# Attention scores in a hybrid decoder step: one 128-row product per part instead of three 64-row products

## The chip, the cores and the metric

The kernel runs on one NeuronCore of a Trainium2 chip. The metric is the device time of one execution in microseconds (us). Engines are named as in the profile: PE (TensorE matmul), PEld (its weight load), DVE (VectorE), ACT (ScalarE), POOL (GpSimd) and SP (SyncE, which here only issues DMAs). Each engine runs its own instructions in order and waits on semaphores for the others.

## The reference

One layer of a decoder step. A projection gives queries, keys, values and gates for two groups of eight heads of 64 channels: "stick-breaking" heads (sb below) and "dilated ALiBi" heads (dl below). The prompt has 1,024 tokens, and there are 64 sample tokens with a cache. What matters here:

```python
q_sb, k_sb, v_sb, g_sb, q_dl, k_dl, v_dl, g_dl = jnp.split(jnp.einsum('btd,de->bte', rmsnorm(x), w_in), ...)
z = einsum('bqhd,bshd->bhqs', q_sb, k_sb) * HEAD_DIM ** -0.5 + bias      # sb scores
log_keep = where(mask, log_sigmoid(-z), 0)                               # then a reversed running sum over keys
a = where(mask, exp(log_sigmoid(z) + log_remain), 0); o = a @ v_sb
s = q_dl @ k_dl * HEAD_DIM ** -0.5 - slope * distance                    # dl: three windows, combined softmax
y = x + rmsnorm(concat(gate(o_sb), gate(o_dl)) @ w_out)
# also returned: the new key and value rows, [token, head * 64 + channel]
```

Everything is float32. The kernel splits each operand into a high part (float32r) and the rest, a low part, and forms a product as high x high + high x low + low x high.

## The kernel before

**Phases and slots.** The heads are taken in pairs: one tile of 128 channels holds head h = 0 in partitions 0 to 63 and h = 1 in 64 to 127. There are eight phases, sb and dl in turn, each one call of `attention` on every engine (phases 3 to 6 are two rounds of a loop over i). Before them comes a lead with the first tile's projections, behind them an output stage. A phase has NS = 40 slots, and every engine walks the slots in the same order, so the lists at the top of the file fix the order of work: in slot s PE turns a block of probabilities (even slots, `turn_rows`, step s/2 of STEPS), forms the scores due (`score`), runs its share of the next tile's projections (`project`, SHARE), and sums values (`values`, step s/2 - 1). The phase "sb" is the one whose value sums are sb; its projections are those of the next dl tile, and the other way round.

**Projections.** K, Q, V and G, each in three chunks of 384, 384 and 256 + 64 tokens (CHUNKS), 8 x 3 matmuls a chunk, in two PSUM banks in turn. `evacuate` empties a bank: for K, ACT copies the high part to `k_hi` (L990) and DVE subtracts to get `k_lo` (L1281), for Q the same with a scale (L992, L1288). A bank is free when DVE is through (`big_free`). For G, ACT waits for a DVE copy of the gate (`gate_min`, L1300), then runs three activations (L998, L1000, L1022).

**Key rows.** The returned key rows need the tile transposed: POOL adds the two parts again (`join_k`, L1626), PE transposes three 128x128 blocks a chunk (`small_group`, "TK", L738) into one of two turn banks (`turn_bank`), DVE copies them to `stage` (L1309), and SP stores them in rows of 512 bytes (L498). The turn banks are shared with `turn_rows`, the value transposes ("TV") and the group means ("M").

**Scores.** Query block n (128 queries) needs keys 0 to 128(n+1), in pieces c of up to 512 keys. `score` makes both heads of a piece at once, each by three products with 64 rows on the array (L781), one PSUM bank a head, and waits until DVE has emptied both banks of the piece before (`copied`). The pieces are due at PIECE_SLOT, negative slots lying in the phase before. Per row (head h, block n), at ROW_SLOT + k: DVE empties the bank and adds bias or table (k = 0, L1411, L1413, L1419), ACT takes exp and, for sb, ln (k = 1, L1093, L1095, L1087), DVE runs the scan or the normalization (k = 2, L1434, L1440), POOL the sb difference (k = 3, L1642) and ACT the sb exp (k = 4, L1100). POOL also splits the weights (`split`, L1608, L1610), in the same queue.

**Use of a row.** Step (h, g, c) needs rows n = 2g and 2g+1 of head h. ACT copies the turned block's high part (`high_part`, L1079), DVE subtracts the low part (`low_part`, L1388), PE sums values (L816, L817). Step 0 is in slot 0; the steps with g = 2 begin in slot 16 for h = 0 and 22 for h = 1. Rows were due pair by pair: block 6 of both heads, block 7 of both, then 5, 4 and so on.

## Time and profile before

| | |
|---|---|
| median of 3 runs | 915.52 us (915.5 to 916.18) |
| profiled execution, span | 915.2 us |
| lead up to the first scores | about 56 us |
| eight phases | about 56 to 735 us (a loop round of two phases: 173.3 us) |
| output stage | about 180 us |
| PE, DVE, ACT, POOL busy | 91%, 64%, 51%, 36% of the span |

The profiled execution's span stands 0.3 us from the median, so sums made against the span carry over. A busy PE in the page counts overlapped matmuls; idle time and the start-to-start distance of matmuls say more. The granted clock (PEclk) has two levels here, 1.2 and 2.4 GHz; 0.94 in a stretch means that part of it ran at the lower one.

### The profile page before, as it was taken

The numbers are of one execution on the slowest core, as the hardware profiler recorded it, in microseconds if no ns is written. First come the engines' busy times: TensorE is split into PE (matmuls) and PEld (weight loads), VectorE is DVE, ScalarE is ACT, GpSimd is POOL, SyncE is SP. The second block draws the span as 40 slices with busy tenths as digits, with TensorE's granted clock in tenths as the row PEclk, the third lists the DMA queues.
The fourth block names the chain that finished last, engine by engine and source line by source line (L and its number), as shares of the span: only waits on it lengthen the run. The fifth ranks groups of instructions, "written<-read, shape, count | busy, mean of one in ns | idle before, by whom it ended". The sixth has DMA issues, their size and how long they took to land.

```text
span 915.2 us, 16525 instructions
## 1 busy us (share of the span) xinstructions
PE 831.0 (91%) x5614; PEld 730.5 (80%) x5614; DVE 585.4 (64%) x1172; ACT 469.9 (51%) x913; POOL 329.2 (36%) x279
## 2 busy tenths in 40 slices
PE   3999989999988999997989999998988679999966
PEld 2888879999877998986879989888867557777744
DVE  5657876675787767676776775778668834353331
ACT  6526554543665554446554543666547643443330
POOL 2335544221465432335454221455401722332212
PEclk9999989999999999998999999999989789999997
DMA  8131212132212121331113132213026645676301
GB/s 273 41 109 39 62 33 82 37 93 75 67 33 86 33 63 33 108 100 34 52 54 88 31 94 79 62 30 89 9 84 205 205 142 185 198 215 214 127 24 46
DMA packets 112359, 83.11 MB, mean 91 GB/s; under 512 B 7890, under 2 KB 106450, under 8 KB 112018
## 3 DMA queue, kind: packets, MB, share of 16 engines
q1 hardware_dynamic: 110610, 69.46, 25.3%
q10 hardware_dynamic: 1664, 12.58, 4.1%
q8 instruction: 46, 0.75, 0.3%
q14 instruction: 39, 0.32, 0.1%
HBM read 64.98 MB, written 25.43 MB: 99 GB/s over the span
## 4 chain that ended last, share of the span: by engine, by line
PE 64%; issue 15%; POOL 7%; ACT 6%; DVE 6%; DMA 1%; POOLq 0%; SPq 0%; ACTq 0%; DVEq 0%
PE proj_bank L693 11%; PE proj_bank L695 10%; PE proj_bank L694 10%; PE sc_bank L921 10%; PE sc_bank L781 5%; PE sc_bank L796 5%; POOL work L1642 3%; PE o_bank L816 3%; PE o_bank L817 3%; POOL w_hi L1608 2%; PE proj_bank L823 2%; PE o_bank L878 2%; POOL w_lo L1610 1%; PE sc_bank L727 1%; DVE split L1388 1%
## 5 line engine op out<-in xcount | busy, mean ns | idle before, releaser
L693 PE MATMUL proj_bank<-h_hi,w_hi 128*128 128x384 f32 (+1 forms) x768 | 278.7, 363 | 0.0
L695 PE MATMUL proj_bank<-h_hi,w_lo 128*128 128x384 f32 (+1 forms) x768 | 254.6, 331 | 0.0
L694 PE MATMUL proj_bank<-h_lo,w_hi 128*128 128x384 f32 (+1 forms) x768 | 254.0, 331 | 0.0
L1388 DVE TENSOR_TENSOR split<-sc_bank,split 128x512 fp32r<-128x512 f32 (+1 forms) x160 | 101.5, 635 | 113.6 <-ACT split L1079 112.9
L693 PEld LDWEIGHTS proj_bank<-h_hi,w_hi 128*128 128x128 f32 x768 | 147.4, 192 | 19.2 <-issue 15.9
L1079 ACT ACTIVATE split<-sc_bank 128x512 fp32r<-128x512 f32 (+1 forms) x160 | 87.9, 550 | 125.3 <-PE sc_bank L796 122.7
L1642 POOL TENSOR_TENSOR work<-work 128x896 f32<-128x896 f32 (+7 forms) x64 | 92.7, 1451 | 164.5 <-DVE work L1434 164.5
L694 PEld LDWEIGHTS proj_bank<-h_lo,w_hi 128*128 128x128 f32 x768 | 147.7, 192 | 1.9 <-issue 1.9
L695 PEld LDWEIGHTS proj_bank<-h_hi,w_lo 128*128 128x128 f32 x768 | 146.7, 191 | 0.0
L796 PE MATMUL sc_bank<-consts,work 128*128 128x128 f32 x576 | 93.2, 281 | 20.3 <-ACT work L1100 13.6
L816 PE MATMUL o_bank<-split,v_st 128*128 128x256 f32 x320 | 87.9, 296 | 19.7 <-DVE split L1388 19.5
L1434 DVE TENSOR_TENSOR_SCAN work<-work 128x896 f32<-128x896 f32 (+7 forms) x64 | 99.0, 1553 | 7.0 <-ACT work L1095 7.0
L796 PEld LDWEIGHTS sc_bank<-consts,work 128*128 128x128 f32 x576 | 72.7, 144 | 30.4 <-ACT work L1100 15.0
L1608 POOL CAST w_hi<-w_raw 128x512 fp32r<-128x512 f32 x64 | 51.3, 801 | 120.8 <-PE proj_bank L695 98.2
L1610 POOL TENSOR_TENSOR w_lo<-w_raw,w_hi 128x512 fp32r<-128x512 f32 x64 | 84.5, 1320 | 5.1
L816 PEld LDWEIGHTS o_bank<-split,v_st 128*128 128x128 f32 x320 | 63.0, 197 | 28.5 <-DVE split L1388 23.0
L817 PE MATMUL o_bank<-split,v_st 128*128 128x256 f32 x320 | 81.9, 289 | 0.0
L1093 ACT ACTIVATE work<-work 128x896 f32<-128x896 f32 (+7 forms) x64 | 43.5, 680 | 40.8 <-POOL work L1642 26.6
L817 PEld LDWEIGHTS o_bank<-split,v_st 128*128 128x128 f32 x320 | 63.5, 199 | 0.5 <-issue 0.5
L921 PE MATMUL sc_bank<-wo_hi,y_hi 128*128 128x512 f32 x144 | 59.9, 416 | 4.3 <-DVE y_lo L1589 4.3
L921 PE MATMUL sc_bank<-wo_hi,y_lo 128*128 128x512 f32 x144 | 60.3, 419 | 0.0
L1087 ACT ACTIVATE work<-work,small 128x896 f32<-128x896 f32 (+7 forms) x64 | 49.4, 772 | 19.5 <-DVE small L1426 14.1
(141 smaller groups left out, 1377.0 us busy)
## 6 DMA issues: line engine op xcount, KB each, us to landing
w_raw<-in_w_in_dram SPq DMA_DIRECT2D x64, 256.0 KB, 2.9
out_dram<-stage SPq DMA_DIRECT2D x32, 192.0 KB
work<-in_x_prompt_dram SPq DMA_DIRECT2D x8, 512.0 KB, 8.7
tables<-in_c_prompt_table_dram ACTq DMA_DIRECT2D x8, 512.0 KB, 4.1
out_dram<-in_cache_k_dil_dram ACTq DMA_DIRECT2D x8, 512.0 KB, 4.3
out_dram<-in_cache_v_dil_dram ACTq DMA_DIRECT2D x8, 512.0 KB, 4.0
kc<-in_cache_k_sb_dram SPq DMA_DIRECT2D x64, 64.0 KB, 1.9
vc<-in_cache_v_sb_dram SPq DMA_DIRECT2D x64, 64.0 KB
```

Source lines behind the costliest of these rows:

```text
L693: mm(o, w_hi[s][:, k, :], h_hi[:, k, c0:c0 + n_all], start=(k == 0), stop=False)
L694: mm(o, w_hi[s][:, k, :], h_lo[:, k, c0:c0 + n_all], start=False, stop=False)
L695: last = mm(o, w_lo[s][:, k, :], h_hi[:, k, c0:c0 + n_all], start=False, stop=(k == NK - 1))
L796: last = mm(bank[:, P * x:P * x + P], work[:, ROW_OFF[h, n] + P * kb:ROW_OFF[h, n] + P * kb + P], ident, start=True, stop=True, is_transpo ...
L816: mm(o, st, a_hi[:, k % 2, at], start=(c == 0 and x == 0), stop=False, skip_group_check=True)
L817: last = mm(o, st, a_lo[:, k % 2, at], start=False, stop=(c == g and x == 1), skip_group_check=True)
L921: last = mm(sc_bank[:, 2 * b + half, :], y[:, b, e, :], w[:, e, 512 * half:512 * half + 512], start=(e == 0 and p == 0), stop=(e == 7 and ...
L1079: av(a_hi[:, k % 2, 0:n], turn_bank(name, ("T", k))[:, 0:n], ACT.Copy).then_inc(high_set, 1)
L1388: ve.tensor_tensor(a_lo[:, k % 2, 0:n], turn_bank(name, ("T", k))[:, 0:n], a_hi[:, k % 2, 0:n].bitcast(F32), ALU.subtract).then_inc(low_se ...
L1434: ve.tensor_tensor_scan(back, back, back, 0.0, ALU.add, ALU.max).then_inc(sb_sum, 1)
L1610: gp.tensor_tensor(w_lo[t % 2][:, ks, :], w_raw[:, h], w_hi[t % 2][:, ks, :].bitcast(F32), ALU.subtract)\
L1642: gp.tensor_tensor(row_tile(r), row_tile(r), sums[:, r % 2, 0:P * (ROWS[r][1] + 1)], ALU.subtract)\
```

## The change

Each head gets its own stacks of 128 partitions. `k_st` holds a head's high part in its own 64 partitions and its low part in the other 64; `q_st` (`q_last` for the last 256 tokens) holds the high part in both halves, and the low part in both halves. A score piece of one head is then two products with 128 rows: (high, high) on (high, low) and (low, low) on (high, low). The copy to the other half is two further ACT copies for each Q chunk, one slot after the chunk (`follow`, semaphore `q_doubled`), and ACT and DVE take the two heads of a K or Q chunk in separate instructions.

Rows and pieces are ordered head by head in the order of STEPS: 24 pieces of one head each, spread over slots -13 to 26, in two banks in turn (a piece waits for the copy of the last but one). `work` is laid out anew, with the regions' reuse in HELD_BY.

The key rows are no longer joined on POOL nor transposed on PE. DVE transposes the projection bank in 32x32 blocks straight into `stage`, and SP stores them by 32-channel strips: four DMAs a chunk with rows of 128 bytes (and eight small ones for the sample tokens), instead of one or two. The K bank comes free after the transpose. The table loads on ACT move from slot 26 to slot 30. The planner's costs change with the pieces.

```diff
-UNITS = _units([("K", 0), ("K", 1), ("TK", 0), ("K", 2), ("Q", 0), ("Q", 1), ("Q", 2), ("V", 0), ("V", 1), ("TV", 0),
+UNITS = _units([("K", 0), ("K", 1), ("K", 2), ("Q", 0), ("Q", 1), ("Q", 2), ("V", 0), ("V", 1), ("TV", 0),
...
-for _group, _behind, _k in ((("TK", 1), ("Q", 0), 1), (("TK", 2), ("Q", 0), 6), (("M", 0), ("K", 0), 6), (("M", 1), ("K", 2), 4)):
+for _group, _behind, _k in ((("M", 0), ("K", 0), 6), (("M", 1), ("K", 2), 4)):
...
-PAIRS = (6, 7, 5, 4, 3, 2, 1, 0)
-ROWS = [(h, n) for n in PAIRS for h in range(2)]
-PIECES = [(n, c) for n in PAIRS for c in range(n // 4 + 1)]
-NPIECES = 2 * len(PIECES)
+
+ROWS = [(h, n) for g in (3, 2, 1, 0) for h in range(2) for n in (2 * g, 2 * g + 1)]
+PIECES = [(h, n, c) for h, n in ROWS for c in range(n // 4 + 1)]
+NPIECES = len(PIECES)
...
-PIECE_SLOT = [-15, -12, -9, -6, 2, 5, 8, 11, 14, 17, 20, 22]
+PIECE_SLOT = [-13, -11, -9, -7, -5, -3, -1, 1, 3, 5, 7, 8, 10, 12, 13, 15, 17, 18, 20, 22, 23, 24, 25, 26]
 LEAD_FROM = NS + PIECE_SLOT[0]
-ROW_SLOT = [PIECE_SLOT[PIECES.index((n, n // 4))] + 2 * h for h, n in ROWS]
+ROW_SLOT = [PIECE_SLOT[PIECES.index((h, n, n // 4))] for h, n in ROWS]
...
-        cost += 3 * piece_columns(p) + 300
+        cost += 2 * max(260, piece_columns(p) + 30)
...
+        q_st0 = sb("q_st0", [P, 4, 6 * P], F32R, main)
+
+        k_st0 = sb("k_st0", [P, 2, SEQ], F32R, main)
...
+                if kind == "K":
+                    sp.wait_ge(big_free, big_no(ph, ("K", j)) + 1)
+                    hold(sp, "sp")
+                    for x in range(4):
+                        cols = bass.ds(i * P + 32 * x, 32)
+                        own = stage[32 * x:32 * x + 32, j % 2].rearrange("p b c -> p (b c)")
+                        dst = rows_p[br][0][c0:c0 + n_p, cols].rearrange("(b p) c -> p b c", p=32)
+                        sp.dma_start(dst, own[:, 0:n_p].rearrange("p (b c) -> p b c", c=32)).then_inc(stage_out[j % 2], 16)
+                        for a in range(2 if j == 2 else 0):
+                            dst = rows_s[br][0][4 * a:4 * a + 4, :, cols]
+                            sp.dma_start(dst, own[:, n_p + 32 * a:n_p + 32 * a + 32]).then_inc(stage_out[j % 2], 16)
+                    return
...
+                    if kind in ("K", "TV"):
+                        store_rows(ph, br, i, kind, j)
...
-                if not (before(a, 1) and p == 0):
-                    pe.wait_ge(copied, NPIECES * a + 2 * p)
+                    pe.wait_ge(q_doubled, 6 * a + 6)
+                if not (before(a, 1) and p < 2):
+                    pe.wait_ge(copied, NPIECES * a + p - 1)
                 cols = piece_columns(p)
-                qq, kk = slice(P * n, P * n + P), slice(512 * c, 512 * c + cols)
-                for h in range(2):
-                    for x, (q, k) in enumerate(((q_hi, k_hi), (q_hi, k_lo), (q_lo, k_hi))):
-                        rows = slice(HD * h, HD * h + HD)
-                        last = mm(sc_bank[:, h, 0:cols], q[br][rows, qq], k[br][rows, kk], start=(x == 0), stop=(x == 2))
-                        if x == 2:
-                            last.then_inc(scored, 1)
-
-            def turn_rows(ph, k, name, before_name):
+                kk = slice(512 * c, 512 * c + cols)
+                out = sc_bank[:, p % 2, 0:cols]
+                mm(out, queries(br, slice(0, P), 0, h, P * n, P), k_st[br][:, h, kk], start=True, stop=False)
+                mm(out, queries(br, slice(0, P), 1, h, P * n, P), k_st[br][:, h, kk], start=False, stop=True).then_inc(scored, 1)
...
-                        av(k_hi[br][:, c0:c0 + n_p], src[:, 0:n_p], ACT.Copy).then_inc(hi_set, 1)
+                        for h in range(2):
+                            av(k_st[br][head_rows(h), h, c0:c0 + n_p], src[head_rows(h), 0:n_p], ACT.Copy).then_inc(hi_set, 1)
                     elif kind == "Q":
-                        av(q_hi[br][:, c0:c0 + n_p], src[:, 0:n_p], ACT.Copy,
-                           scale=(SCALE if br == 0 else -SCALE)).then_inc(hi_set, 1)
+                        for h in range(2):
+                            av(queries(br, head_rows(h), 0, h, c0, n_p), src[head_rows(h), 0:n_p], ACT.Copy,
...
+                    elif kind == "Q":
+                        act.wait_ge(big_free, big_no(ph, (kind, j)) + 1)
+                        for h in range(2):
+                            av(both_parts(br, head_rows(1 - h), h, j), both_parts(br, head_rows(h), h, j).bitcast(F32), ACT.Copy)\
+                                .then_inc(q_doubled, 1)
...
+                if group[0] == "Q" and group[1] < 2:
+                    follow(0, 0, 0, ("first", [group]))
...
                     if kind == "K":
-                        ins = ve.tensor_tensor(k_lo[br][:, c0:c0 + n_p], src[:, 0:n_p], k_hi[br][:, c0:c0 + n_p].bitcast(F32),
-                                               ALU.subtract)
+                        for h in range(2):
+                            dve.wait_ge(hi_set, high_no(ph, kind, j) + h)
+                            ve.tensor_tensor(k_st[br][head_rows(1 - h), h, c0:c0 + n_p], src[head_rows(h), 0:n_p],
+                                             k_st[br][head_rows(h), h, c0:c0 + n_p].bitcast(F32), ALU.subtract)
                         if j == 2:
                             ve.tensor_copy(kept(1), tail)
-                            ins = ve.tensor_copy(turn[:, j % 2, n_p:n_all], tail)
+                        stored = {0: 0, 1: 0, 2: 64}[j]
+                        if not (isinstance(ph, int) and ph == 0 and stored == 0):
+                            dve.wait_ge(stage_out[j % 2], STORED[j % 2] * ph + stored)
+                        ins = ve.transpose(stage[:, j % 2].rearrange("p b c -> p (b c)")[:, 0:n_all], src[:, 0:n_all])
                     elif kind == "Q":
                         c = SCALE if br == 0 else -SCALE
-                        ins = ve.scalar_tensor_tensor(q_lo[br][:, c0:c0 + n_p], src[:, 0:n_p], c,
-                                                      q_hi[br][:, c0:c0 + n_p].bitcast(F32), ALU.mult, ALU.subtract)
+                        for h in range(2):
+                            dve.wait_ge(hi_set, high_no(ph, kind, j) + h)
+                            ins = ve.scalar_tensor_tensor(queries(br, head_rows(h), 1, h, c0, n_p), src[head_rows(h), 0:n_p], c,
+                                                          queries(br, head_rows(h), 0, h, c0, n_p).bitcast(F32), ALU.mult, ALU.subtract)
                         if j == 2:
...
-                    elif kind == "TK":
-                        stored = {0: 0, 1: 0, 2: 16}[j]
-                        if not (isinstance(ph, int) and ph == 0 and stored == 0):
-                            dve.wait_ge(stage_out[j % 2], 64 * ph + stored)
-                        nb = n_p // P
-                        ins = ve.tensor_copy(stage[:, j % 2, 0:nb, :].rearrange("p b c -> p (b c)"), src[:, 0:n_p])
-                        if j == 2:
-                            ins = ve.tensor_copy(stage[0:NSAMP, j % 2, 2, :], src[0:NSAMP, 2 * P:3 * P])
...
+                h, n, c = PIECES[p]
+                r = ROWS.index((h, n))
...
+                dve.wait_ge(scored, NPIECES * a + p + 1)
...
-            def join_k(ph, br, j):
-                c0, n_p, _ = CHUNKS[j]
-                pool.wait_ge(big_free, big_no(ph, ("K", j)) + 1)
-                if not before(ph, 1):
-                    pool.wait_ge(gate_mul, 3 * ph)
-                gp.tensor_tensor(turn[:, j % 2, 0:n_p], k_hi[br][:, c0:c0 + n_p].bitcast(F32),
-                                 k_lo[br][:, c0:c0 + n_p].bitcast(F32), ALU.add).then_inc(turn_set, 1)
```

## Rows read from the trace of the kernel before

**Rows 1.** The page: span, and busy time of the engines.

```profile
span 915.2 us, 16525 instructions
PE 831.0 (91%) x5614; PEld 730.5 (80%) x5614; DVE 585.4 (64%) x1172; ACT 469.9 (51%) x913; POOL 329.2 (36%) x279
```

**Rows 2.** Windows by phase; columns: us, then busy us of each engine, PEclk, DMA share, GB/s.

```profile
56.00:137.00 81.00, 76.63 (x478) 69.29 (x475) 61.08 (x94) 46.39 (x76) 41.20 (x34) 0.96 0.19 59
...
223.60:310.42 86.82, 80.14 (x525) 72.96 (x523) 64.97 (x106) 54.38 (x93) 43.79 (x34) 0.98 0.21 65
310.42:396.90 86.48, 86.48 (x582) 79.11 (x581) 59.06 (x156) 40.61 (x93) 22.09 (x24) 1.00 0.24 72
396.90:483.69 86.79, 77.08 (x493) 69.92 (x489) 62.34 (x100) 52.75 (x89) 43.86 (x34) 0.94 0.18 54
...
570.00:657.00 87.00, 81.04 (x529) 73.59 (x526) 65.53 (x109) 54.56 (x95) 45.69 (x36) 0.98 0.17 51
657.00:735.00 78.00, 61.68 (x379) 52.78 (x378) 57.96 (x139) 47.75 (x97) 24.30 (x20) 0.87 0.47 155
```

**Rows 3.** Timeline of PE, 410 to 464 us: start, us, engine, line, [idle before <-releaser].

```profile
413.18 0.55 PE L796 MATMUL sc_bank<-consts,work 128*128 128x128 f32 x3 [1.23 <-DVE split L1388]
...
423.29 0.39 PE L816 MATMUL o_bank<-split,v_st 128*128 128x256 f32 x1 [2.19 <-DVE split L1388]
...
427.03 1.11 PE L796 MATMUL sc_bank<-consts,work 128*128 128x128 f32 x4 [3.06 <-issue]
...
463.91 0.66 PE L796 MATMUL sc_bank<-consts,work 128*128 128x128 f32 x4 [3.23 <-ACT work L1100]
```

**Rows 4.** Timeline of ACT at 411 us.

```profile
410.99 0.53 ACT L998 ACTIVATE turn<-turn 128x384 f32<-128x384 f32 x1 [3.30 <-DVE turn L1300]
```

**Rows 5.** Timeline of PE around one score piece of 512 keys.

```profile
310.14 0.28 PE L817 MATMUL o_bank<-split,v_st 128*128 128x256 f32 x1
310.35 0.50 PE L781 MATMUL sc_bank<-k_hi,q_hi 64*128 64x512 f32 x2
...
311.26 0.44 PE L693 MATMUL proj_bank<-h_hi,w_hi 128*128 128x384 f32 x1
311.54 0.34 PE L694 MATMUL proj_bank<-h_lo,w_hi 128*128 128x384 f32 x1
```

**Rows 6.** Timeline of PE around one score piece of 128 keys.

```profile
304.11 0.60 PE L796 MATMUL sc_bank<-consts,work 128*128 128x128 f32 x4
...
305.42 0.34 PE L694 MATMUL proj_bank<-h_lo,w_hi 128*128 128x384 f32 x1
```

**Rows 7.** The chain that ended last, in order of time: start, us, what.

```profile
759.63 0.87 PE proj_bank L823 x8
760.50 2.32 PE sc_bank L921 x10
```

**Rows 8.** Groups of instructions by line and form: busy us, mean ns | idle before.

```profile
L1281 DVE TENSOR_TENSOR k_lo<-proj_bank,k_hi 128x384 fp32r<-128x384 f32 x16 | 8.8, 550 | 13.2 <-ACT k_hi L990 13.1
L1288 DVE SCALAR_TENSOR_TENSOR q_lo<-proj_bank,q_hi 128x384 fp32r<-128x384 f32 x16 | 8.8, 550 | 6.2 <-ACT q_hi L992 6.1
L1309 DVE COPY stage<-sc_bank 128x384 f32<-128x384 f32 x16 | 8.8, 548 | 0.2 <-PE sc_bank L738 0.2
L1434 DVE TENSOR_TENSOR_SCAN work<-work 128x384 f32<-128x384 f32 x8 | 10.8, 1351 | 0.0
L990 ACT ACTIVATE k_hi<-proj_bank 128x384 fp32r<-128x384 f32 x16 | 7.7, 480 | 1.1 <-PE proj_bank L695 0.9
L1100 ACT ACTIVATE work<-work 128x768 f32<-128x768 f32 x8 | 6.7, 837 | 2.6 <-POOL work L1642 2.6
L1626 POOL TENSOR_TENSOR turn<-k_hi,k_lo 128x384 f32<-128x384 f32 x16 | 17.2, 1074 | 60.7 <-DVE k_lo L1281 60.7
```

**Rows 9.** The page, DMA queues: packets, MB, share of 16 engines.

```profile
q1 hardware_dynamic: 110610, 69.46, 25.3%
```

**Rows 10.** Timeline of SP: one store of key or value rows being issued.

```profile
396.60 0.40 SPq L498 DMA_DIRECT2D out_dram<-stage  x1
```

More of the change, by code:

```diff
@@ L198, in turn_order @@
 def turn_order(name):
-    out = [("T" + k, j) for k in "K" for j in range(3)] if name == "first" else []
+    out = []
     for s in range(NS):
@@ L282, in hymba_step @@
         tables = sb("tables", [P, 2, SEQ], F32, main)
-        x_in = [work[:, D * t:D * t + D] for t in range(9)]
-        pre_row = work[:, 9 * D:10 * D]
+        x_in = [work[:, D * t:D * t + D] if t < 7 else x_late[:, t - 7] for t in range(9)]
+        pre_row = x_late[:, 2]
         junk = head_t
@@ L1178, in attention @@
                         copy_window(i, 0 if kind == "sb" else 1, 0 if s == 12 else 1)
-                    if kind == "dl" and first == 0 and not last and s == 26:
+                    if kind == "dl" and first == 0 and not last and s == 30:
                         load_table(0, 2 * i + 2)
@@ L1422, in copy_scores @@
-                if kind == "dl" and c == 1:
-                    for h in range(2):
-                        r = ROWS.index((h, n))
-                        dve.wait_ge(row_min, 8 * i + r + 1)
-                        ve.tensor_tensor(small[:, 4 + r % 4:5 + r % 4], small[:, 4 + r % 4:5 + r % 4], small[:, r % 4:r % 4 + 1], ALU.min)\
-                            .then_inc(copied, 1)
+                if kind == "dl" and p in (0, 4):
+                    dve.wait_ge(table_in[h], 16 * i + 16)
+                when, step = FREE_AT[h, n]
@@ new lines, in copy_scores @@
+                if c == 0 and not (before(a, 1) and when < 0):
+                    dve.wait_ge(turned, NSTEPS * (a + when) + step)
+                dve.wait_ge(scored, NPIECES * a + p + 1)
+                row = row_tile(r)[:, 512 * c:512 * c + cols]
+                if kind == "sb":
+                    b, past = small[:, 20 + h:21 + h], cols - P if final else cols
+                    if past:
+                        ins = ve.tensor_scalar(row[:, 0:past], sc_bank[:, p % 2, 0:past], b, LINEAR, ALU.add, ALU.min)
+                    if final:
+                        ins = ve.scalar_tensor_tensor(row[:, past:cols], sc_bank[:, p % 2, past:cols], b, mask_t[:], ALU.add, ALU.min)
+                    ins.then_inc(copied, 1)
+                    return
@@ L1664, in attention @@
                             difference(i_, r)
-                    ended = ended_at(now, then, s, 0)
-                    for group, j in ended[3][1]:
-                        if group == "K":
-                            join_k(*ended[0:2], j)
                     for h in range(2):
```

174 lines of the change are left out of this document (78 added, 96 removed).

## The prediction

> **What bounds the kernel now.** The page first: of a span of 915.2 us PE is busy 91%, DVE 64%, ACT 51%, POOL 36% [rows 1]. That share is an average over stages, so the windows come next [rows 2]. In the dl phase from 310.42 to 396.90 PE has no idle time. In the sb phases (those whose windows hold the sb scan and difference) it lacks 4.4, 6.7, 9.7 and 6.0 us in the four windows up to 657 us, 26.8 us in all, and in the same windows the granted clock is 0.96, 0.98, 0.94 and 0.98: at 1.00 they would have been 3.2, 1.7, 5.2 and 1.7 us shorter, 11.8 us. So of some 600 us PE is the bound for all but 38.6, and a PE instruction removed there is time gained. From 657 to 735 us it is another matter: PE is busy for 61.7 of 78 us and DVE for 58.0, and the rows' chain through ACT and DVE sets the pace. The output stage is not touched.
>
> Then the idle time by place [rows 3]. One loop round (310.42 to 483.69, 173.3 us) has four stalls: 1.23 and 2.19 us for a low part (slots 36 and 38 of the dl phase), 3.06 us before step 0 of the sb phase, 3.23 us for an sb exp before step (0, 2, 0) in slot 16, 9.7 us together. The last has a plain cause: row (0, 4) has its exp in slot 15 and is used in slot 16. The first three are a convoy: in slots 30 to 39 DVE has four scans of 896 or 1,024 keys and double score copies, the gate's copy stands behind a scan in DVE's queue, and ACT, which must take the gate next, stood 3.30 us for it [rows 4], with the high part of the next step behind.
>
> **The change part by part.** The sum is made against the profiled 915.2 us; the median is 0.3 above.
>
> *Scores.* Around a piece of 512 keys, from the last value product to the second projection product, 1.40 us pass [rows 5]. Six products of 512 columns lie in 0.91 us of it, although ten such products with 128 rows take 2.32 us [rows 7], 0.232 each: six would need 1.39. So the two heads' 64-row products ran two at a time, and six cost little more than three (0.70); the rest, 0.2 us inside and 0.2 at the two edges (310.14 to 310.35 for a product of 0.12, 311.26 to 311.54 for one of 0.17), comes with the change of shape. After: 0.12 + 4 x 0.232 + 0.17 = 1.22 us, 0.18 less. Around a piece of 128 keys 1.31 us pass [rows 6]; at 0.109 us for a 128-column product [rows 7] four transposes, four products and 0.17 make 1.05, 0.26 less. A phase has twelve such pairs, six of 512: 6 x 0.18 + 6 x 0.22 = 2.4 us, and 17 us in the seven phases in which PE binds. Bounds: if the edges stay, about 0; at 0.26 everywhere, 22.
>
> The Trainium skill, "TensorEngine Tiling (Array Packing)", Theoretical Speedup, says that products with a contraction of 64 or less can run two at a time; by that alone the change would turn three widths into four, 4 x 0.232 for 3 x 0.232. The same page, Key Properties, says that a change of tiling mode drains the array, which is what the edges in rows 5 look like. By the first alone the sum comes out as the third rival below.
>
> *Key rows.* Nine transposes a tile leave PE, 9 x 0.109 = 1.0 us [rows 7], eight times: 8 us. Three joins of up to 1.07 us leave POOL [rows 8], where sb differences wait behind them. On DVE three block transposes replace three copies of 0.55 [rows 8]. No row shows a block transpose; nearest is that copy from the same bank, 0.55, and the dearest DVE row of that shape is a scan, 1.35. I take 0.55, since it reads and writes as much as the copy. The Trainium skill, "VectorE: DVE Perf Modes", The three transpose paths, gives 311 ns for 128x128 (in bf16); an estimate for 384 columns from that is not above the value taken, and the sum by it would be the same.
>
> SP issues 20 DMAs a tile where it issued 4, at 0.4 us [rows 10] some 6 us more of 87; behind them stand the loads of G's weights, not due for ten slots. About 3,300 packets a tile more, at the queue's mean (25.3% of 16 x 915.2 us over 110,610 packets, 33 ns [rows 9]) 7 us of 16 engines beside PE; the staging buffer is next needed seven slots later, about 14 us. Cost: none. If that cover is gone, DVE stands in the third K chunk and holds its bank.
>
> *Evacuation.* ACT gets three K and three Q instructions more, 0.48 us at most (2.7 us), and six copies of 512 or 768 elements, 0.84 at most (4.5): 7.2 us a phase. DVE gets six subtractions of 0.55 at most: 2.8 us [rows 8]. All of it lies beside PE. A bank now waits for two ACT and three DVE instructions, some 2.6 us instead of 1.0, where PE spends 4.2 us (24 products of 0.17) in the other bank. The new wait of ACT's copies for Q's bank holds up the high parts behind it if DVE is late; the first score of a phase waits for the last copy, due seven slots earlier. In the lead alone this is on the path: 0.4 + 0.4 us for the second head and 2 x 0.6 for the copies, +2 us.
>
> *Order of rows.* Rows (0, 4) and (0, 5) have their exp in slots 9 and 12 for slot 16: the 3.23 us go. Step 0 needs the first two rows, not three of four. In slots 30 to 39 there are three large scans instead of four, with single copies; the gate still stands behind one. So of the convoy's 6.5 us I keep half, 3.2, and of the clock's loss, which follows the stalls, half, 2.6 of 5.2. Of 14.9 us a round 9.1 come back, 61%; of the 38.6 us that is 24.
>
> What is late next is DVE. Its work a round is 59.06 + 62.34 = 121.4 us [rows 2] plus 5.6; in a round of 160 that is 79%, where no window shows over 75% (65.53 of 87.00). In slots 39 to 10 of the sb phase it gets scans of (1, 6), (1, 7), (0, 4) and (0, 5), the gate, the group means and three longer K evacuations, a backlog of a few us. I charge 1.5 us a phase, about half of a stall of rows 3: +10.5. Below this bound is 0, above it the first rival.
>
> Sum: 915.2 - 17 - 8 - 24 + 10.5 + 2 = 878.7, say 878 us. Fastest end: all 38.6 back, scores 22, no new wait: 915.2 - 22 - 8 - 38.6 + 2 = 849.
>
> **The rivals.** *DVE sets the pace* at its best share of 75%: a round takes 127.0 / 0.753 = 168.7 us instead of 173.3, 4.6 less, 16 us in three and a half rounds, 2 back in the lead: 901. For it: 79% was never reached over a phase; against it: a good part of DVE's idle time before was waiting for PE.
>
> *Slower: the block transpose is dear.* DVE holds the bank and, behind it, every low part. At 75% a round is longer than now once DVE's work passes 173.3 x 0.753 = 130.5 us, that is 3.5 us more for six transposes: from 1.13 us for 384 columns on. At the scan's 1.35 DVE has 131.8 us, a round takes 175.0, and the time is 915.2 + 6 + 2 = 923; at four times the copy, 2.2 us, 946. For it: no row shows the operation. Against it: other DVE rows from PSUM with 384 columns take 0.55.
>
> *The full-row products don't save*: four widths cost a third more than three, with the edges still there. Nine widths of 512 a head and phase give 9 x 0.232 = 2.1 us more instead of 2.4 less, over seven phases 32 us worse than the forecast: 910. Rows 5 speak against it, since 0.4 us there are paid for the shape.
>
> **How the numbers follow.** Forecast (849 to 895): 0.65. DVE's pace (895 to 908): 0.18. Full rows no gain (908 to 916): 0.05. Slower, by the transpose: 0.12. Most of the forecast's own error is in how much of the stalls returns. The range 850 to 908 leaves out 0.04 below and 0.16 above. About 0.2% is what a measurement can tell from no change: faster 0.86, same 0.02, slower 0.12.
>
> **What would show it.** Right: no wide step at the edges of a score piece, and projection steps of 0.17 us straight after a score; PE idle under 6 us a round, none of it before slot 16 of sb; block transposes near 0.55 us; DVE near 79%. Wrong: PE idle behind low parts in sb slots 0 to 12 with DVE above 80% busy (the first rival); transposes above 1.1 us (the second); score steps above 0.25 us for 512 columns (the third); PE waiting for `copied` or for a bank of K.

## The result, and the profile after

The changed kernel takes 926.74 us (median, 924.9 to 928.05), the kernel before 915.84 in the same comparison (915.5 to 916.18): a ratio of 1.0114, interval 1.0098 to 1.0129. It is 1.1% slower where I had forecast 878 us. The profiled execution is at 925.8 us, 10.6 above that of before [rows 1].

The page of the kernel after, span and busy time of the engines, and its DMA queue:

```profile
span 925.8 us, 16369 instructions
PE 814.5 (88%) x5350; PEld 732.8 (79%) x5350; DVE 615.8 (67%) x1204; ACT 528.5 (57%) x1009; POOL 299.4 (32%) x255
...
q1 hardware_dynamic: 138418, 69.46, 26.3%
```

Against [rows 1] PE has 16.5 us less, DVE 30.4 and ACT 58.6 more, POOL 29.8 less, and the span is longer: PE waits more than it was relieved of. The queue carries 27,808 packets more than in [rows 9], 3,476 a tile where about 3,300 were worked out; no wait of an engine between 250 and 600 us goes back to it.

Windows of one loop round after, a dl phase and an sb phase from their first step to the next phase's (us, then busy us of PE, PEld, DVE, ACT and POOL, granted clock, DMA):

```profile
343.90:429.80 85.90, 77.98 (x503) 73.77 (x502) 65.73 (x144) 49.26 (x97) 23.31 (x21) 0.99 0.25 69
429.80:517.80 88.00, 80.87 (x501) 75.82 (x501) 65.27 (x121) 58.88 (x108) 35.24 (x33) 0.97 0.21 56
```

The same two phases took 86.8 and 86.4 us before (from the same steps, 340.2 to 513.4 us, where PE was busy for 163.5 of 173.2 us). The round is 173.9 us now: 158.9 us of PE work, 4.6 less, and 15.0 us of idle time, 5.3 more. The gain of the dl phases (0.9 us here) is lost, and more, in the sb phases (1.6 us here, 4.6 and 6.8 in two others).

The same sums over the first seven phases, each from its first step to the next phase's, before (85.8 to 675.9 us) and then after (87.0 to 685.2):

```profile
sum 590.10, PE 559.83 PEld 508.83 DVE 423.32 ACT 326.16 POOL 233.14; mean PE 79.98 PEld 72.69 DVE 60.48 ACT 46.59 POOL 33.31
...
sum 598.20, PE 543.60 PEld 509.42 DVE 454.75 ACT 379.20 POOL 208.64; mean PE 77.66 PEld 72.77 DVE 64.96 ACT 54.17 POOL 29.81
```

PE's work falls by 16.2 us, and its idle time rises by 24.3, from 30.3 to 54.6.

What PE waited for from 250 to 600 us, nearly two rounds (line, releaser: us in total, times, longest), first before:

```profile
PE sc_bank L796 <- ACT work L1100: 6.9, 4, 3.2
PE o_bank L816 <- DVE split L1388: 6.5, 3, 2.2
PE sc_bank L796 <- issue: 3.1, 1, 3.1
PE sc_bank L796 <- DVE split L1388: 2.5, 2, 1.2
```

and after:

```profile
PE o_bank L846 <- DVE split L1424: 9.9, 7, 2.2
PE proj_bank L731 <- DVE stage L1327: 8.0, 4, 3.4
PE sc_bank L826 <- issue: 3.6, 1, 3.6
PE sc_bank L826 <- DVE split L1424: 3.5, 6, 0.7
PE sc_bank L826 <- ACT work L1139: 2.6, 2, 1.3
PE sc_bank L812 <- DVE work L1447: 2.2, 2, 1.1
```

That is 19.0 us before and 31.0 after (with 1.2 us in two rows left out). The wait for a probability (ACT L1100, now L1139) shrank as forecast: it is the stall before step (0, 2, 0) of [rows 3], which is gone; what is left stands before step (1, 2, 0). In its place PE waits for the bank of the third K chunk (L1327), for score copies (L1447) and more often for low parts.

The pieces of the forecast's own prices came out near. One score piece of 512 keys after, from the last value product, in the timeline of PE; then the block transposes by line (duration in ns, min/median/max):

```profile
397.53 0.28 PE L847 MATMUL o_bank<-split,v_st 128*128 128x256 f32 x1
397.64 0.40 PE L812 MATMUL sc_bank<-k_st,q_last 128*128 128x512 f32 x1
397.88 0.40 PE L813 MATMUL sc_bank<-k_st,q_last 128*128 128x512 f32 x1
398.11 0.49 PE L770 MATMUL sc_bank<-consts,turn 128*128 128x128 f32 x3
```

```profile
L1327 DVE STREAM_TRANSPOSE stage<-proj_bank x24: 505/582/584, 31.8 to 635.0; 128x384 f32<-128x384 f32 x16, 128x320 f32<-128x320 f32 x8
```

The two products of 512 columns follow at 0.24 and 0.23 us, and no wide step stands at an edge of this piece as it did in [rows 5]. (In 24 of the 96 pieces with 512 keys, those straight behind a block's transposes, the first step is 0.31 us.) The transpose takes 0.58 us, where I took 0.55 and the slower rival needed 1.13.

Now the stall of 3.4 us, at its place in the sb phase: the timelines of ACT, DVE, POOL and PE after (start, us, engine, line, [idle before <-releaser]):

```profile
451.62 0.84 ACT L1132 ACTIVATE work<-work 128x768 f32<-128x768 f32 x1 [3.04 <-DVE work L1447]
...
461.11 0.84 ACT L1139 ACTIVATE work<-work 128x768 f32<-128x768 f32 x1 [4.04 <-POOL work L1666]
...
455.81 0.69 DVE L1424 TENSOR_TENSOR split<-sc_bank,split 128x512 fp32r<-128x512 f32 x1 [4.23 <-ACT split L1118]
456.42 0.74 DVE L1445 TENSOR_SCALAR work<-sc_bank,small 128x512 f32<-128x512 f32 x1
457.08 1.75 DVE L1466 TENSOR_TENSOR_SCAN work<-work 128x768 f32<-128x768 f32 x1
458.75 0.67 DVE L1377 TENSOR_TENSOR head_t<-head_t,mean_t 128x512 f32<-128x512 f32 x1
459.45 2.17 DVE L1380 SCALAR_TENSOR_TENSOR gated<-head_t,norm_w,gated 128x512 f32<-128x512 f32 x1
461.66 0.86 DVE L1320 TENSOR_TENSOR k_st<-proj_bank,k_st 64x256 fp32r<-64x256 f32 x2
462.53 0.22 DVE L1323 COPY samp<-proj_bank 128x64 f32 x1
462.67 0.51 DVE L1327 STREAM_TRANSPOSE stage<-proj_bank 128x320 f32<-128x320 f32 x1
...
458.91 2.17 POOL L1666 TENSOR_TENSOR work<-work 128x768 f32<-128x768 f32 x1 [8.69 <-DVE work L1466]
...
463.23 0.45 PE L731 MATMUL proj_bank<-h_hi,w_hi 128*128 128x384 f32 x1 [3.38 <-DVE stage L1327]
```

Read it from the top. ACT stands 3.04 us for DVE's score copy of row (0, 5), with DVE's next high part queued behind that exp; so DVE stands 4.23 us for the high part, with the row's scan queued behind; so POOL stands 8.69 us for the scan, and ACT 4.04 us for POOL. When DVE goes on, low part, copy, scan and gate come before the bank that PE waits for. Each engine stands in its fixed order for another one, though none of the three is busy for more than 77% of any of these phases.

### The profile page after: what moved, and what is told of

Read it like the earlier page. It is cut to its first block, busy times and chain, and to the rows that moved or that the text cites. A ratio compares the mean times of both kernels' runs of the same rounds, so it can differ in the third digit from the quotient of the medians.

```text
span 925.8 us, 16369 instructions
## 1 busy us (share of the span) xinstructions
PE 814.5 (88%) x5350; PEld 732.8 (79%) x5350; DVE 615.8 (67%) x1204; ACT 528.5 (57%) x1009; POOL 299.4 (32%) x255
## 4 chain that ended last, share of the span: by engine, by line
PE 43%; issue 23%; DVE 14%; ACT 11%; POOL 6%; DMA 1%; POOLq 0%; SPq 0%; DVEq 0%; ACTq 0%
PE sc_bank L951 9%; PE proj_bank L731 6%; PE proj_bank L733 6%; PE proj_bank L732 6%; POOL work L1666 3%; PE sc_bank L826 2%; DVE work L1466 2%; DVE split L1424 2%; ACT split L1118 2%; PE o_bank L908 2%; ACT work L1132 2%; PE o_bank L846 2%; PE sc_bank L812 2%; PE o_bank L847 2%; PE sc_bank L813 2%
## 5 line engine op out<-in xcount | busy, mean ns | idle before, releaser
L731 PE MATMUL proj_bank<-h_hi,w_hi 128*128 128x384 f32 (+1 forms) x768 | 269.8, 351 | 15.9 <-DVE stage L1327 15.9
L1666 POOL TENSOR_TENSOR work<-work 128x896 f32<-128x896 f32 (+3 forms) x64 | 94.0, 1469 | 210.4 <-DVE work L1466 208.3
L846 PE MATMUL o_bank<-split,v_st 128*128 128x256 f32 x320 | 85.4, 288 | 25.9 <-DVE split L1424 25.6
L1118 ACT ACTIVATE split<-sc_bank 128x512 fp32r<-128x512 f32 (+1 forms) x160 | 87.4, 548 | 35.5 <-PE sc_bank L826 32.1
L1640 POOL CAST w_hi<-w_raw 128x512 fp32r<-128x512 f32 x64 | 43.3, 677 | 190.0 <-PE proj_bank L733 166.4
L1466 DVE TENSOR_TENSOR_SCAN work<-work 128x896 f32<-128x896 f32 (+3 forms) x64 | 91.5, 1430 | 9.5 <-ACT work L1134 9.5
L846 PEld LDWEIGHTS o_bank<-split,v_st 128*128 128x128 f32 x320 | 62.1, 194 | 34.2 <-DVE split L1424 29.3
L1642 POOL TENSOR_TENSOR w_lo<-w_raw,w_hi 128x512 fp32r<-128x512 f32 x64 | 83.8, 1310 | 5.1
L847 PE MATMUL o_bank<-split,v_st 128*128 128x256 f32 x320 | 80.7, 285 | 0.0
L1126 ACT ACTIVATE work<-work,small 128x896 f32<-128x896 f32 (+3 forms) x64 | 49.6, 774 | 46.1 <-DVE small L1458 32.9
L1132 ACT ACTIVATE work<-work 128x896 f32<-128x896 f32 (+3 forms) x64 | 43.7, 683 | 50.6 <-DVE work L1447 33.8
L847 PEld LDWEIGHTS o_bank<-split,v_st 128*128 128x128 f32 x320 | 62.4, 195 | 0.6 <-issue 0.5
```

Source lines behind the costliest of these rows:

```text
L731: mm(o, w_hi[s][:, k, :], h_hi[:, k, c0:c0 + n_all], start=(k == 0), stop=False)
L846: mm(o, st, a_hi[:, k % 2, at], start=(c == 0 and x == 0), stop=False, skip_group_check=True)
L847: last = mm(o, st, a_lo[:, k % 2, at], start=False, stop=(c == g and x == 1), skip_group_check=True)
L1118: av(a_hi[:, k % 2, 0:n], turn_bank(name, ("T", k), odd)[:, 0:n], ACT.Copy).then_inc(high_set, 1)
L1466: ve.tensor_tensor_scan(back, back, back, 0.0, ALU.add, ALU.max).then_inc(sb_sum, 1)
L1642: gp.tensor_tensor(w_lo[t % 2][:, ks, :], w_raw[:, h], w_hi[t % 2][:, ks, :].bitcast(F32), ALU.subtract)\
```

## The experiments

Theories, as the expectations name them. A: DVE's total work sets the pace (the first rival; 131.0 us of 173.9 is its share of 0.753). B: single places in DVE's order hold PE. C: ACT's added work holds PE. D, later E: the chain of a row, whose links stand one slot apart in the orders of three engines, stands in itself. F and G, last: the chain became tight through the score form's added evacuations, or through the rows' places. Each ratio is to the kernel before on the same chip (917.0 to 917.6 us there).

**Evacuation first** (`evac_first`). In DVE's slot:

```
+ evacuate(*ended_at(now, then, s, 0))
  for off, r in rows_at(s, 2): ... running_sum(...)
  finish(...); follow(...)
- evacuate(*ended_at(now, then, s, 0))
```

> The changed kernel with one difference: in each slot VectorE empties the projection bank (low parts, block transpose) before it runs that slot's scans and normalisations, not after. No work is added or taken away. Theory A, VectorE's total work sets the pace (the measured round of 173.9 us is its 131 us of work at a share of 0.753): nothing changes, 925 to 928 us. Theory B, a few places of VectorE's own order hold PE: the stall of 3.5 us before the second Q chunk in each sb phase, which waits for the third K chunk's bank behind a scan and the gate, goes, four times, and nothing of like size takes its place: 910 to 916 us. Theory C, ScalarE's added copies hold PE: within 3 us of no change.

944.8 us, 1.031 (1.029 to 1.033): 18 us slower than the change, what no theory had. The bank is no longer in the list of what PE waits for (250 to 616 us), but low parts cost 21.6 us instead of 13.4, and ACT stands for POOL's differences 19.2 us in one sb phase (10.3 after). Over the seven phases PE idles 62.1 us instead of 54.6, and its own work takes 555.3 us instead of 543.6: in the four sb phases the granted clock was 0.95 to 0.96, after the change 0.96 to 1.00. So DVE's order matters by more than the whole loss; that it is the delayed scans, and not the gate behind the bank, this run alone does not show.

**Query copies by DMA** (`q_by_dma`).

```
- av(both_parts(...1 - h...), both_parts(...h...), ACT.Copy).then_inc(q_doubled, 1)
+ sp.dma_start(both_parts(...1 - h...), both_parts(...h...)).then_inc(q_doubled, 16)
```

> The changed kernel with one difference: from the second tile on, the copies that put each head's query rows on the other 64 partitions (six a tile, 4 x 0.845 + 2 x 0.631 = 4.6 us of ScalarE) are made by two DMAs from SBUF to SBUF behind each Q chunk, issued by SyncE. Theory C, ScalarE's added work delays high parts and probabilities: 4.6 us off 58 to 60 in an sb phase takes the stalls at step (1,2,0) and before the scores of slots 25 and 28 with it, 2 to 4 us a phase: 905 to 916 us. Theory A: VectorE's work is the same, 924 to 929. Theory B: only the stall of 1.5 us in slot 22 of sb goes: 918 to 924.

926.9 us, 1.011 (1.009 to 1.013): no change, in the range of A; C's and B's are missed. In the profiled execution the gain was made and lost again. Windows of the 14th to 16th and of the 16th to 26th slot of an sb phase, after, then with the DMA (columns as above):

```profile
459.40:466.70 7.30, 3.92 (x26) 3.65 (x25) 5.79 (x10) 3.28 (x5) 5.81 (x5) 1.00 0.25 80
466.70:488.70 22.00, 19.60 (x129) 18.81 (x128) 17.55 (x32) 20.03 (x34) 10.38 (x9) 1.00 0.28 78
```

```profile
458.00:467.90 9.90, 6.51 (x27) 6.22 (x25) 8.35 (x14) 3.76 (x6) 5.86 (x5) 0.66 0.23 66
467.90:487.40 19.50, 19.47 (x129) 18.93 (x128) 15.30 (x29) 14.90 (x27) 10.43 (x9) 1.00 0.50 138
```

ACT was 91% busy in the second stretch (20.03 of 22.0); with 5.1 us less it no longer holds PE there, 2.5 us. In the first stretch PE stands 3.38 us for the bank in both kernels, but here the granted clock comes back at the lower level (1.2 GHz) behind it, and the stretch is 2.6 us longer. (I wrote later that the wait for the bank had grown; it had not, it was the clock.) Over the seven phases PE idles 47.4 us instead of 54.6, and its work takes 5.2 us longer. So the clock behind the first stall hid most of what the second stretch was worth. This compares one execution of each kernel: over the whole of it the change was granted 0.967 there and 0.961 in its three others, so how far the clock explains the equal medians stays open.

**No key rows** (`no_key_rows`): the block transposes are made for the first tile only.

```
+ if isinstance(ph, int) and ph == 0:
      ins = ve.transpose(stage[:, j % 2]..., src[:, 0:n_all])
```

> The changed kernel without the block transposes from the second tile on (the key rows that are stored there are those of the first tile and so not the reference's); the DMAs stay. VectorE loses 3 x 0.56 = 1.7 us a phase, 3.4 a round. Theory A: a round is 3.4 / 0.753 = 4.5 us shorter, three and a half times: 909 to 913 us. Theory B: the third K chunk's bank comes free 0.6 us sooner in four sb phases and little else moves: 921 to 925. Theory C: nothing, 925 to 928.

919.8 us, 1.003 (1.001 to 1.005). 11.8 us less of DVE (21 transposes of 0.56) give 6.9 us: between A (14 to 18) and B (2 to 6). DVE is late in places, but not the pace of the whole.

**Key rows alone** (`keyrows_only`): the kernel before, with the transposes and strip-wise stores of the change, its scores and order as they were.

```
- ins = ve.tensor_copy(turn[:, j % 2, n_p:n_all], tail)     # and TK groups, join_k
+ ins = ve.transpose(stage[:, j % 2]..., src[:, 0:n_all])
```

> The kernel before with one part of the change alone: the key rows go out through VectorE's 32x32 block transposes and the strip-wise DMAs; scores, order of rows and evacuations are those of before, the PE transposes of K and GpSimd's joins are gone. PE loses 9 x 0.109 us a tile, eight tiles: if that part does on its own what I worked out, 915.5 - 8 = 907 us, with GpSimd's differences 2.9 us a phase earlier perhaps 902. If the transposes' hold on the K bank brings waits of its own (in the changed kernel PE's weight loads stood 16 us for it, seven times), 912 to 918. If VectorE's pace is what counts, its work is the same as before and the time too, 913 to 917.

900.4 us, 0.981 (0.978 to 0.984): 16.6 us faster, twice what I had worked out for this part, and below every range set out for this run. PE's waits from 250 to 600 us:

```profile
PE o_bank L817 <- DVE split L1384: 4.7, 2, 2.3
PE sc_bank L797 <- issue: 3.2, 1, 3.2
PE sc_bank L797 <- ACT work L1101: 2.6, 3, 1.2
PE sc_bank L797 <- DVE split L1384: 1.6, 2, 0.8
```

That is 12.1 us against 19.0. The stall before step (0, 2, 0) falls from 3.2 to 1.2 us; the difference of row (0, 4) that it waits for, in the timeline of POOL, before and with the key rows alone:

```profile
459.82 1.55 POOL L1642 TENSOR_TENSOR work<-work 128x640 f32<-128x640 f32 x1
...
446.37 1.58 POOL L1630 TENSOR_TENSOR work<-work 128x640 f32<-128x640 f32 x1 [1.42 <-DVE work L1430]
```

Before, the row's scan had ended at 458.08 (455.92 + 2.16), and the difference stood 1.7 us behind a join (at 454.07) and two weight splits in POOL's queue; without the joins POOL is through with the splits early and starts when the scan ends. The other parts, scores and order, therefore cost 26 us on top of this one.

**The gate behind the bank** (`gate_last`).

```
- follow(*ended_at(now, then, s, 1))
  evacuate(*ended_at(now, then, s, 0))
+ follow(*ended_at(now, then, s, 1))
```

> The changed kernel with one difference: in a slot VectorE normalises and gates the last tile's chunk (0.67 + 2.17 us) after it has emptied the projection bank, not before; the scans keep their place ahead of both. Theory B, the third K chunk's bank behind the gate holds PE: the stall of 3.4 us in slot 14 of sb shrinks to 0.6, four times: 913 to 917 us. Theory D, formed after the first runs: in the sb phases the chain of a row (VectorE's copy, ScalarE's exp and ln, VectorE's scan, GpSimd's difference, ScalarE's exp, each in its own place of an engine's fixed order, one slot after the other) sets the pace, and a wait taken away in one place comes back in the next: 921 to 927. Theory A, VectorE's total work: 925 to 928.

917.0 us, 0.999 (0.998 to 1.000): 10 us back, at the upper end of B's range. The waits for the bank go from 8.0 to 1.2 us in the two rounds. Low parts still hold PE for 14.3 (10.8 before a value product and 3.5 before a step).

**Longer distances** (`longer_lags`). The links of a row stand 2, 3, 4 and 6 slots behind its last score copy:

```
- soften at rows_at(s, 1); running_sum (s, 2); difference (s, 3); probability (s, 4)
+ soften at rows_at(s, 2); running_sum (s, 3); difference (s, 4); probability (s, 6)
```

> The changed kernel with one difference: each link of a row's chain stands later in its engine's order: exp and ln two slots behind the last score copy (was one), scan or normalisation three (was two), difference four (was three), last exp six (was four). No work is added or taken away. Theory D, the one-slot links make ScalarE stand for VectorE (3.0 us at 451.6) and GpSimd (4.0 us at 461.1) with high parts queued behind: 2 to 5 us a sb phase come back: 905 to 917 us. Theory A: 925 to 928. Theory B: the bank's stall stays: 921 to 927.

932.7 us, 1.017 (1.015 to 1.019), slower than the change, but what PE waits for is another list altogether (250 to 600 us, all of it):

```profile
PE sc_bank L826 <- ACT work L1139: 22.9, 8, 4.4
PE o_bank L846 <- DVE split L1424: 4.0, 2, 2.0
```

No bank, no score copy, hardly a low part: the chain no longer stands in itself. It is only late: the last exp comes after the step that needs it. PE does not wait longer for it (53.7 us of idle time in the seven phases, 54.6 after); the time is lost in the lead, 91.1 us to the first step instead of 87.0, and in PE's work, 549.4 us instead of 543.6, with a granted clock of 0.91 to 0.95 in the sb phases. All three ranges are missed. The list asks for earlier rows with the same distances.

**The loop written out, and a row earlier** (`keyrows_unrolled`, `keyrows_early`): key rows alone, `for i in range(1, NPAIR - 1)` on each engine in place of the loop instruction; then also `PIECE_SLOT = [..., 2, 4, 7, 10, ...]` for `[..., 2, 5, 8, 11, ...]`.

> The kernel before with the key rows by block transposes, and the loop over the two middle tile pairs written out on each engine, so that no engine branches back between the fourth and the fifth phase. If the 3 us that PE idles there is the branch back (the idle time ends with an issue, not a semaphore), 900.4 - 3 = 897 us. If it is the row chain like elsewhere at a change from dl to sb, 900 to 901.

> As keyrows_unrolled, and the score pieces of the rows of block 5 (second half) and block 4 one slot earlier, so that row (0, 4) has its last exp in slot 14 and not 15 for its use in slot 16. The stall of 1.5 us that is left before step (0, 2, 0) goes, 1.0 to 1.5 us four times: 892 us. If VectorE's pace is what the sb phases are bound by, it comes back further on: 896 to 897.

895.1 us, 0.976 (0.973 to 0.979), and 891.2, 0.971 (0.970 to 0.973). From the last step of the fourth phase to the first of the fifth 10.1 us pass with the loop and 7.1 written out, as at the other changes from dl to sb: the stall before 427.03 in [rows 3] is the branch back, and no convoy. The second takes away what was left before step (0, 2, 0), and it does not come back further on. One round of it, a dl and an sb phase (columns as above):

```profile
328.50:411.60 83.10, 79.69 (x528) 72.14 (x526) 57.99 (x131) 43.84 (x85) 25.07 (x20) 1.00 0.25 71
411.60:492.40 80.80, 80.47 (x526) 73.64 (x527) 64.03 (x122) 49.56 (x95) 36.21 (x33) 0.98 0.23 60
```

In the sb phase PE idles 0.3 us with DVE at 79%, and here too the links of a row stand one slot apart. So one-slot links do not hold PE wherever they stand; it takes the changed kernel's places of the rows or its added work as well.

**Gate and query copies together** (`gate_q`).

> The changed kernel with the gate behind the bank (as in gate_last) and the query copies by DMA (as in q_by_dma) together. Apart they gave -10 and 0; in the second the stall of 1.6 us in slot 22 had gone, and the wait for the third K chunk's bank had grown by as much. If the stalls are separate places of the fixed order (theory B), the second gain shows once the first place is mended: 917 - 4 x 1.6 = 910 to 912 us. If VectorE's total work sets the pace (theory A), 916 to 919.

915.9 us, 0.9985 (0.997 to 1.000): 1.1 less than the gate alone, just below A's range. B's separate places don't add up.

**Earlier rows, without and with the longer distances** (`early_rows`, `early_lags`):

```
- PIECE_SLOT = [-13, -11, -9, -7, -5, -3, -1, 1, 3, 5, 7, 8, 10, 12, 13, 15, 17, 18, 20, 22, 23, ...]
+ PIECE_SLOT = [-13, -11, -10, -9, -8, -6, -4, -2, 0, 2, 4, 6, 8, 10, 11, 13, 15, 16, 20, 21, 22, ...]
- (1, 0): AREA[1] + 12, (1, 1): AREA[1] + 13        # WORK_LEN = 41 * P
+ (1, 0): 41, (1, 1): 42                            # WORK_LEN = 44 * P
```

> The changed kernel with the scores of rows (0, 7) to (1, 1) one to three slots earlier (rows (1, 0) and (1, 1) get 3 blocks of work of their own, so that row (1, 7) need not wait for them); the links of a row keep their distance. Theory E, a row's chain is both too late and too tight: earlier rows alone take away the waits for a probability (2.6 us in two rounds) and leave VectorE and ScalarE standing for one another as now: 920 to 927 us. Theory A: 925 to 928. If lateness is all, 905 to 912.

> The changed kernel with the earlier rows and the longer distances (2, 3, 4 and 6 slots) together. The kernel with the longer distances alone waited in the two middle rounds 22.9 us for probabilities and 4.0 for low parts, and for no bank and no score copy. Theory E: these 22.9 us go, 11 a round, and nothing comes for them: 932.7 - 3.5 x 11 = 890 to 897 us, with the same work on every engine. Theory A, VectorE's 131 us a round at a share of 0.753: 925. Theory B, single places: 910 to 920.

943.3 us, 1.028 (1.026 to 1.030), and 898.2, 0.978 (0.976 to 0.981). Earlier alone is 16.5 us worse than the change; with the distances it is 28.5 better. The first shows the ring at its plainest (timelines of ACT, DVE and POOL, columns as above):

```profile
463.93 0.74 ACT L1139 ACTIVATE work<-work 128x640 f32<-128x640 f32 x1 [7.16 <-POOL work L1666]
...
466.77 1.12 DVE L1320 TENSOR_TENSOR k_st<-proj_bank,k_st 64x384 fp32r<-64x384 f32 x2 [4.50 <-ACT k_st L1021]
...
461.36 1.04 POOL L1661 TENSOR_TENSOR mean_t<-head_t 128x512 f32<-128x512 f32 x1 [8.37 <-DVE gated L1380]
```

ACT stands 7.16 us for POOL's difference; that stands in POOL's order behind the squares, which waited 8.37 us for DVE's gate; and DVE, past the gate, stands 4.50 us for a K high part that is queued in ACT behind the exp that waits for POOL. With longer distances the same work on every engine gives 45 us less. The sums over the first seven phases, earlier rows alone (87.3 to 700.8 us) and then with the distances (87.4 to 657.8):

```profile
sum 613.50, PE 553.44 PEld 522.20 DVE 445.98 ACT 381.77 POOL 207.03; mean PE 79.06 PEld 74.60 DVE 63.71 ACT 54.54 POOL 29.58
...
sum 570.40, PE 539.08 PEld 514.76 DVE 447.66 ACT 379.73 POOL 213.32; mean PE 77.01 PEld 73.54 DVE 63.95 ACT 54.25 POOL 30.47
```

PE idles 60.1 us in the one and 31.3 in the other; a further 14.4 us are PE's own work, granted a lower clock in the first (0.92 to 0.98 in a phase, against 0.93 to 1.00). Here, then, waiting cost more than its own length. Theory A falls with this pair. E's mechanism is borne out, and its size for the pair came near (898.2 for 890 to 897), but not for the earlier rows alone: it had 920 to 927, and lateness alone is refuted too.

**The version that beats both** (`early_best`, `early_unrolled`, `early_best_gate`): early_lags with the loop written out and the query copies by DMA; without the DMA; and with the gate behind the bank as well.

> As early_lags, with the query copies by DMA and the loop written out. By the sizes found so far: 5 us less for the loop, and up to 4 for ScalarE if it still holds high parts: 882 to 890 us, below the 891 of the version with the key rows alone. Theory A: 918.

> As early_lags, with the loop written out and the query copies left on ScalarE: it divides the 18.5 us between early_lags and early_best. In early_lags the steps from slot 20 to 26 of an sb phase took 15.3 us where early_best took 11.2, beside the query copies: if that is all theirs, 4 x 4 = 16 us, and the loop gives 3: 894 to 896 us. If the loop gives more, as with the key rows alone (5.3), 892 to 893.

> As early_best, with the gate behind the bank. With the longer distances no stall stood for a bank, so its place should matter no more: 878 to 881 us. If it frees low parts after the change from dl to sb as well (3.7 us before slot 2 in two rounds), 872 to 876.

879.7 us, 0.958 (0.956 to 0.960), just below its range; 894.4, 0.976 (0.974 to 0.977); 878.7, 0.958 (0.956 to 0.960). So the loop gives 3.8 of the 18.5 us and the query copies 14.7, which gave nothing in the change as it was: once the other stalls are gone, what ACT gains arrives (the four sb phases are 13.8 us shorter in the profiles). The gate's place is worth 1 us at most, within the intervals, where it was worth 10. The waits of early_best from 250 to 600 us, and one round of it:

```profile
PE o_bank L855 <- DVE split L1433: 7.3, 2, 3.7
PE sc_bank L835 <- DVE split L1433: 1.7, 2, 0.9
```

```profile
324.30:404.90 80.60, 76.94 (x503) 73.96 (x502) 62.13 (x140) 44.48 (x90) 25.81 (x23) 1.00 0.31 86
404.90:483.70 78.80, 77.99 (x503) 75.07 (x503) 66.06 (x127) 54.16 (x102) 34.17 (x31) 0.98 0.28 75
```

31.0 us of waiting have become 9.0, the round is 159.4 us, and DVE is busy for 128.2 of it, 80.4% (83.8% of the sb phase).

**What tightened the chain** (`single_evac`, `single_evac_q`): the change, with K and Q emptied by one instruction for both heads from the third tile on; then also without the query copies there.

```
+ av(k_st[br][:, 0, c0:c0 + n_p], src[:, 0:n_p], ACT.Copy).then_inc(hi_set, 2)
+ ve.tensor_tensor(k_st[br][:, 1, c0:c0 + n_p], src[:, 0:n_p], k_st[br][:, 0, ...], ALU.subtract)
```

> The changed kernel with K and Q emptied by one instruction for both heads, as before, on ScalarE and on VectorE from the third tile on; the scores are then not the reference's (the other head's rows hold old values). ScalarE loses 5 instructions of 0.44 to 0.49 us a phase, VectorE as many of about 0.55; order, scores and query copies stay. Theory F, the added evacuations tightened the chain: 926.7 falls to 895 to 906 us. Theory G, the rows' places in the order did (one-slot links, a row every three slots), and the evacuations only add their own time to it: 916 to 922.

> As single_evac, and without the query copies from the third tile on (4.6 us of ScalarE a phase). All the work that the score form adds to ScalarE and VectorE is then gone, and what is left of the change is the full-row products, the order of rows and the key rows. Theory F: 885 to 897 us. Theory G: 912 to 920.

915.3 us, 0.998 (0.997 to 0.999), and 913.1, 0.995 (0.994 to 0.997). With all that the score form adds to ACT and DVE taken away in six of the eight tiles, 13.6 us come back of the 47 that early_best wins. That is G's side: the rows' places and distances did most of it, and the added work its share. For the places this is by exclusion: the order of rows of before under the new scores wasn't tried.

## Why the prediction was wrong

- **What bounds the kernel: right.** PE's work and PE's waits are the account, at the clock granted; the waits moved the time.
- **Scores, 17 us: right in size.** Products follow at 0.24 us. Where little stalls, a round has 154.93 us of PE work (early_best) against 160.16 with the old scores and the key rows (keyrows_early, its round cut at the same steps): 5.2 us, 2.6 a phase for the 2.4 forecast. Here the rule on pairs of 64-row products weighed in the prediction (the Trainium skill, "TensorEngine Tiling (Array Packing)", Theoretical Speedup) would have made the change a loss; the trace goes with its Key Properties, the drained array at a change of mode.
- **Key rows, 8 us: mis-sized, by the joins.** PE's work fell as said (163.49 to 161.26 us a round, 2.2 for 2.0). That GpSimd's differences stood behind the joins I saw and priced at nothing; alone this part gave 16.6. The transposes took 0.58 us, so the slower rival's mechanism did not occur, though its span of 923 to 946 holds the time. The prediction's estimate from the 311 ns of the Trainium skill, "VectorE: DVE Perf Modes", The three transpose paths, does not come out as said: scaled to three times the columns it is 0.93 us, above the 0.55 taken and the 0.58 measured. The sum would have been the same.
- **The stalls that should come back, 24 us: the step that failed, with the next.** The forecast had PE idle under 6 us a round; 15.0 were measured, and over the seven phases 54.6 instead of 30.3 before. The one before step (0, 2, 0) went, as said. The 3.06 us before 427.03 I counted to the convoy; they are the loop's branch (keyrows_unrolled: 10.1 to 7.1 us) and could not come back. For the others I had an argument on fewer scans, not on who stands for whom.
- **New waits, 1.5 us a phase: mis-sized.** I took DVE's backlog as a load (79% of a round) and charged half a stall. Against the key rows alone PE waits 31.0 us instead of 12.1 in the two rounds, some 4.7 a phase more; in the round shown above PE idles 7.4 us more than there, 5.9 of them in the sb phase. Of the signs set out for being wrong, the last came: PE waited for a bank of K (8.0 us in the two rounds) and for `copied` (2.2). What I left out is who stands for whom: copy, exp and ln, scan, difference and exp one slot apart on engines that also carry the high and low parts that PE waits for. The distance alone is not the cause, since keyrows_early has it and hardly waits; with the new places of the rows it was too short. Two slots more for the chain and earlier rows give 898.2 us. With the loop written out and the query copies by DMA, which are no part of the change, the time is 879.7 us, a round 159.4 with DVE at 80.4%, where 878, 160 and 79% were said; so near a hit for another kernel is luck.
- **The first rival** (DVE at 75% at best, 901 us) gives the measured round by its formula, 131.0 / 0.753 = 174 (DVE's work had been summed to 127.0), and is wrong all the same: early_lags and early_best run DVE's work at a higher share. A share that no window exceeds was the mark of the order, not of the engine.
- **The query copies and second evacuations** I laid beside PE "all of it". In the slots 16 to 26 of sb ACT was 91% busy, the copies included. Both together cost 13.6 us in the change, by the tiles from the third on; the copies alone gave 14.7 by DMA in the mended order and nothing in the change.

## What to carry to other kernels

Where several engines work in fixed orders, read for each planned move not only how busy an engine will be but which instruction stands behind which wait, once around all engines: here a chain whose links are one slot apart stood in itself with no engine but PE over 77% busy, and with other places of the rows it did not, with DVE at 79%. Move the distance between links and the start of the chain together; either alone made this kernel slower (by 6 and by 16.5 us), both together made it 28.5 us faster. And judge a part of a change alone: one of the three parts of this one was worth 16.6 us, and the whole was a loss.

## What the runs showed of the hardware

The gate's second product on DVE (L1380) takes 0.75 us in 14 of its 18 places and 2.17 in four, one in each sb phase, where GpSimd's difference runs beside it (458.91 to 461.08 and 459.45 to 461.62 above); beside the 14 no instruction of GpSimd runs. In each of the four the product ends some 0.55 us after the difference, and with the gate behind the bank, where a weight split runs beside it, the longest is 0.985. Those 1.4 us lie ahead of the bank that PE waits for, 1.4 of its 3.4. The Trainium skill, "GPSIMD Engine Reference", Key points, says that GpSimd shares its SBUF interfaces with VectorE and that the two contend where a DVE instruction has two SBUF inputs; the trace agrees, and the price here was 1.4 us a time.

The clock after one and the same stall, in one execution of each kernel: behind some 3.4 us of idle PE the stretch to the 16th slot was granted 1.00 in the change in three sb phases, and 0.66 to 0.81 with the query copies by DMA, where it took 1.6 to 2.6 us longer. The branch back of a loop on five engines cost 3.0 us of PE's time between two phases and 3.8 to 5.3 us of the whole.
